# Layer 1's cumulated decays kept in DRAM by steps instead of by heads

### Which function is being tuned?

```python
def ssd_chunk_step(S, inp):
    x, dt, a, Bm, Cm = inp
    c = x.shape[1]
    acum = jnp.cumsum(a, axis=1)                      # cumulated decays, one per token and head
    causal = jnp.tril(jnp.ones((c, c), dtype=bool))[None, :, :, None, None]
    lmat = jnp.exp(jnp.where(causal, acum[:, :, None] - acum[:, None], -jnp.inf))
    cb = jnp.einsum('bign,bjgn->bijg', Cm, Bm)
    y = jnp.einsum('bijg,bijgr,bjgrp->bigrp', cb, lmat * dt[:, None], x)
    y = y + jnp.einsum('bign,bgrpn->bigrp', Cm, S) * jnp.exp(acum)[..., None]
    a_last = acum[:, -1]
    w = jnp.exp(a_last[:, None] - acum) * dt
    S = jnp.exp(a_last)[..., None, None] * S + jnp.einsum('bjgn,bjgr,bjgrp->bgrpn', Bm, w, x)
    return S, y
```

### Which lines change?

The decays lie in DRAM as [step, head, column] with 128 columns per step, where they lay as [head, all columns]. The store of group 0 becomes two transfers, step 0 and steps 1 to 4; that of group 1 remains one. The spread of a full step reads 8 heads times 128 columns that lie next to each other, 4 KB, for each partition, where it read 8 pieces of 512 B; step 0 still reads 8 pieces of 96 B. The waits for the store count one transfer more.

```diff
-    for name, shape in (("gq", [U, 7 * P, T]), ("sq", [U, 10 * P, T]), ("acd", [SH, T]), ("meta_rows", [NM, D]),
+    for name, shape in (("gq", [U, 7 * P, T]), ("sq", [U, 10 * P, T]), ("acd", [STEPS, SH, P]), ("meta_rows", [NM, D]),
...
     def store(self, sp, G):
         sp.wait_ge(self.scanned, G + 1)
-        c, n = GROUP_COL[G], GROUP_LEN[G]
-        sp.dma_start(self.d["acd"][:, c:c + n], self.room(G)[2]).then_inc(self.stored, 16)
+        ac, q = self.room(G)[2], GROUP_STEPS[G]
+        if G == 0:
+            sp.dma_start(self.d["acd"][0, :, 0:C0], ac[:, 0:C0]).then_inc(self.stored, 16)
+            ac, q = ac[:, C0:], q[1:]
+        sp.dma_start(self.d["acd"][q[0]:q[-1] + 1].rearrange("s h c -> h s c"),
+                     ac.rearrange("h (s c) -> h s c", c=P)).then_inc(self.stored, 16)
+
+    def all_stored(self, engine, G):
+
+        engine.wait_ge(self.stored, 16 * (G + 2))
...
-            sp.wait_ge(self.sizes.stored, 16 * (G + 1))
+            self.sizes.all_stored(sp, G)
...
-        sp.dma_start(self.decay(u, s), d["acd"][HPG * u:HPG * u + HPG, c:c + n].unsqueeze(0).to_broadcast(
+        sp.dma_start(self.decay(u, s), d["acd"][s, HPG * u:HPG * u + HPG, 0:n].unsqueeze(0).to_broadcast(
             [P, HPG, n])).then_inc(self.acb_in[e % 2], 16)
...
-            act.wait_ge(self.sizes.stored, 16 * (group_of(s) + 1))
+            self.sizes.all_stored(act, group_of(s))
```

### Where does the old version spend its time?

The page is one execution under the profiler, slowest core; times in us unless marked ns, Lnnn a source line. Parts: engine busy times, 40 slices in busy tenths (PEclk is TensorE's granted clock), DMA queues, the critical chain, the costliest instruction groups (busy, mean ns, idle before and its releaser), DMA issues. The chain is left out here.

```text
span 1590.0 us, 26072 instructions
## 1 busy us (share of the span) xinstructions
PE 1493.3 (94%) x8922; PEld 1254.9 (79%) x8922; DVE 1186.8 (75%) x2595; ACT 824.1 (52%) x1837; POOL 247.6 (16%) x430
## 2 busy tenths in 40 slices
PE   6999999899999989998999999989989999999985
PEld 5979787667888868898898988867768778787764
DVE  4555587957786897967887798985968777587785
ACT  4734353445555544546665665563636464645451
POOL 5010113001330200012111111120002210000012
PEclk9999999999999999999999999999999999999998
DMA  6464455345476542547864864853585685655651
GB/s 190 132 174 114 137 153 147 109 128 155 139 176 185 149 124 65 150 118 178 235 153 126 231 179 134 233 141 93 160 215 152 162 207 124 176 141 141 172 154 60
DMA packets 312190, 242.78 MB, mean 153 GB/s; under 512 B 32808, under 2 KB 283500, under 8 KB 311900
## 3 DMA queue, kind: packets, MB, share of 16 engines
q1 hardware_dynamic: 302140, 208.28, 48.4%
q0 software_dynamic: 9920, 32.84, 7.5%
HBM read 180.40 MB, written 64.97 MB: 154 GB/s over the span
## 5 line engine op out<-in xcount | busy, mean ns | idle before, releaser
L1438 PE MATMUL bank<-h,w 128*128 128x268 f32 (+1 forms) x4752 | 835.6, 330 | 26.8 <-ACT w L856 22.0
L1438 PEld LDWEIGHTS bank<-h,w 128*128 128x128 f32 x4752 | 700.3, 191 | 103.6 <-issue 32.9
L872 DVE TENSOR_TENSOR w<-w_raw,w 128x1024 fp32r<-128x1024 f32 x132 | 160.9, 1219 | 43.9 <-ACT w L856 43.3
L841 PE MATMUL bank<-s_w_out,s_yt_hi 128*128 128x512 f32 (+2 forms) x544 | 168.3, 399 | 3.2 <-DVE s_ys L2499 2.5
L856 ACT ACTIVATE w<-w_raw 128x1024 fp32r<-128x1024 f32 x132 | 138.7, 1051 | 18.7 <-DMA w_raw<-in_ssd_w_in_dram 18.6
L1516 DVE SCALAR_TENSOR_TENSOR conv<-before_conv,cw,conv 128x260 f32<-128x260 f32 (+2 forms) x216 | 125.3, 580 | 4.2
L841 PEld LDWEIGHTS bank<-s_w_out,s_yt_hi 128*128 128x128 f32 (+2 forms) x544 | 96.2, 180 | 30.1 <-issue 4.2
L841 PE MATMUL bank<-g_w_out,g_ot_hi 128*128 128x512 f32 (+2 forms) x288 | 97.7, 428 | 0.0
L841 PE MATMUL bank<-s_w_out,s_yt_lo 128*128 128x512 f32 x240 | 94.7, 395 | 0.0
L2288 ACT ACTIVATE s_decay<-s_decay,t_ac 128x128 f32<-128x128 f32 (+1 forms) x288 | 85.4, 379 | 1.2
L1920 DVE COPY_PREDICATED g_attn<-g_lmask,bank 128x128 f32<-128x128 int32 (+1 forms) x208 | 60.7, 292 | 32.6 <-PE bank L1902 24.4
(11 more groups left out here) (246 smaller groups left out, 2528.9 us busy)
## 6 DMA issues: line engine op xcount, KB each, us to landing
w_raw<-in_ssd_w_in_dram SPq DMA_DIRECT2D x80, 512.0 KB, 4.2
w_raw<-in_gla_w_in_dram SPq DMA_DIRECT2D x48, 512.0 KB, 4.0
s_decay<-kept_acd SPq DMA_DIRECT2D x32, 512.0 KB, 8.3
w_raw<-in_ssd_w_out_dram SPq DMA_DIRECT2D x30, 512.0 KB, 4.1
g_chunk<-kept_gq SPq DMA_DIRECT2D x32, 448.0 KB, 4.9
s_chunk<-kept_sq SPq DMA_DIRECT2D x32, 384.0 KB, 4.9
kept_sq<-stage SPq DMA_DIRECT2D x80, 134.0 KB, 4.3
kept_sq<-stage SPq DMA_DIRECT2D x40, 256.0 KB, 4.7
```

The source lines that it names most:

```text
L841: last = pe.matmul(bank[0:r, :], yt[a][:, k, 0:r], wo[:, b, 512 * half:512 * half + 512], start=(k + a + b == 0), stop=(k == tiles - 1 and ...
L872: dve.tensor_tensor(self.part(i, 1), self.raw(i), hi, ALU.subtract).then_inc(self.w_lo, 1)
L1438: last = pe.matmul(bank[:, 0:n], w[:, p.tile % 2, a, k, :], h[:, b, k, c:c + n], start=(i == 0), stop=(i == len(terms) - 1))
```

### What were the times without the change?

| | us |
|---|---|
| median of three | 1593.02 |
| the profiled execution's own time | 1591.7 |
| span of its profile | 1590.0 |
| TensorE matmuls busy | 1493.3 (94%) |
| VectorE busy | 1186.8 (75%) |
| ScalarE busy | 824.1 (52%) |
| GpSimd busy | 247.6 (16%) |
| queue of SyncE's transfers (q1), share of 16 engines | 48.4% |
| granted TensorE clock, mean share of full speed | 0.984 |

### What was predicted before the run?

TensorE was taken to bound the kernel; 1 to 3 us saved from waits behind the DMA, less perhaps half a microsecond for the split store, took 1593.0 to about 1591.5 us, range 1584 to 1598; within 0.3% had chance 0.59.

### What happened to the run time?

Run time went down by 0.83%.

The changed kernel takes 1581.44 us (median of six, 1579.39 to 1584.04); the kernel before, with more runs of it by then, 1594.64 (1591.62 to 1597.14). The ratio is 0.9917, 95% interval 0.9904 to 0.9930: 13 us faster, outside the predicted range. The two profiled executions have spans of 1590.0 and 1578.5 us, a difference of 11.5.

What follows compares the result with a forecast made beforehand.

Steps and rivals of the forecast that it cites:

- TensorE bounds the kernel, only waits that reach its matmuls count: Where the change acts TensorE is busy 205.30 of 210 us and 433.31 of 450; only waits reaching its matmuls matter.
- Both shapes of piece take the same time, so the spread's 8.3 us are mostly its queue: Weight loads of 512 B and 4 KB pieces land in 4.2 and 4.1 us; little expected from the spread itself.
- A tenth to a fifth of 25.2 us, passed on at half, 1 to 3 us: Saving from ScalarE's waits for spreads (6.6 us) and input weights (18.6 us), half of it reaching TensorE.
- the weights' waits went almost whole: Faster case beyond the bound: ScalarE's waits for weights nearly vanish, about 1584 us; faster by over 0.3% had chance 0.28.
- 128 partitions reading the same 4 KB may land some 4 us later: Slower case: the spread's 36 consumers wait for part of it, about 1600 us; slower had chance 0.13.
- The term for the split store: Extra issue for three store transfers instead of two, perhaps half a microsecond lost, issued long before it is read.

### Why was the prediction wrong?

**The main cause.** The kernel became 13 us faster (1594.64 to 1581.44 us, ratio 0.9917) because the 8 pieces that all 128 partitions read in a spread (the load that puts the decays of 8 heads on every partition) no longer lie in rows of 4192 B; the piece of 4 KB has little to do with it. With the new layout but 8 pieces of 512 B per partition, 1 KB apart, the kernel took 1582.45 us. With rows by heads it took 1616.03 us at 4096 B and 1584.72 at 4608, all the rest alike but for where the 24 columns of step 0 are kept. In rows of 4192 B the 8 pieces begin only 96 B further on in each next stretch of 4096 B, in rows of 4096 B at the same place, in rows of 4608 B 512 B further on. Take one spread, that of unit 3, step 3, and the 5 us that begin some 5 us after its issue: there the core's DMA moved 74 GB/s with rows of 4096 B, 85 with 4192, 229 with 4608, 322 with pieces 1 KB apart and 330 with one piece of 4 KB. That spread landed 11.0 us after its issue in the kernel before and 6.4 in the changed one, and the weights issued behind it after 13.5 and 7.6 us. The row length alone does not do it: with 8 pieces of 512 B from rows of 4192 B, but different ones for each partition, the old kernel took 1580.49 us.

**"TensorE bounds the kernel, only waits that reach its matmuls count": held.** Its busy time is 1493.3 us before and 1492.5 after. Of the 11.5 us between the two profiled executions, 8.4 lie at one place, behind the spread of unit 3, step 3: the matmuls' wait of 6.91 us for a weight tile that ScalarE could not yet round, and 1.5 us by which the next 18 matmuls ran longer at the lower clock (5.90 against 4.41 us; the granted clock fell to 0.50 while TensorE had nothing to do). With only the spread ahead of this place in the new layout, 1 of 36, the kernel took 1585.48 us, 8 to 9 us less than before; with all in the new layout but this one, 1588.34, and the wait was 6.9 us again. By these two runs the one place is worth 7 to 9 us and the other spreads together 4 to 6; where these arise was not isolated. In the two profiled executions the changed kernel is 2.2 us ahead when this spread is issued and gains 0.9 after the place. ScalarE's direct wait for spreads fell too (6.6 us to 1.0); how much of that reached the matmuls is not shown.

**"Both shapes of piece take the same time, so the spread's 8.3 us are mostly its queue": this step failed, in its second half.** The weight loads did show that pieces of 512 B and of 4 KB land alike (4.2 and 4.1 us), and the run with 8 near pieces (1582.45 us) bears out that the size counts for nothing that can be seen here. But the weights' pieces are different ones for each partition. From this it does not follow that 8 pieces read 128 times are as quick: the core's DMA moved 85 GB/s in the stretch of the old spread and over 300 in that of the new one. The prediction took the change for one of size, and had no term for the place in DRAM, which the same diff moves. The new layout took 2.0 of the typical spread's 8.3 us away, so most of these may be the queue, as the prediction said; at the one place that mattered it took away 4.6 of 11.0.

**"A tenth to a fifth of 25.2 us, passed on at half, 1 to 3 us": mis-sized by that step.** ScalarE's waits for input weights and for spreads fell from 25.2 us to 7.2, by 18.0, not by 2.5 to 5. The matmuls' wait for rounded weights fell from 15.7 to 8.0 us, by 7.7, so it was about the half that was assumed; the slower clock behind a wait came on top. The prediction had the time fall to 1584 us only if the weights' waits went almost whole; it fell below that with 6.2 of their 18.6 us left. The typical spread landed only 2.0 us sooner. That median hid the case that mattered, where ScalarE began on the weights behind the spread 17.2 us after the issue of the chunk, and then 10.2.

**"128 partitions reading the same 4 KB may land some 4 us later": did not happen.** They land 2.0 us sooner, and the core's DMA moved 330 GB/s meanwhile. The danger was real, but lay on the other side: the old layout had it. The term for the split store was right to be small: with only one spread in the new layout the kernel had the old store and an extra one (1585.48 us), and with only one spread in the old layout the new store and an extra one (1588.34); both followed the spread.

**What stays open.** Why a row length near 4096 B slows this spread, in the DRAM or on the way to it, no run shows. That pieces at one place modulo 4096 B share something is an inference from three row lengths and two nearer spacings; the three lengths leave the same remainders (0, 96 and 512 B) by 2048 B as by 4096 B, and no run tells the two apart. Whether the reads must be repeated is open too: in the run with different pieces for each partition they also fell on every place modulo 4096 B, and no run had different pieces all at one place. With pieces 4608 B apart the DMA still moved less than with near ones in the stretch of that spread (229 and 262 against 322 and 315 GB/s), so the distance may count a little for itself. The Trainium skill, "DMA: Bandwidth & Descriptors", section "Latency and other measured facts", tells of row lengths of 4 and 8 MiB at half the rate of 512 KiB, where 4 KiB more on 4 MiB restored it and 192 B more did not, and calls channel aliasing an inference. Those are far longer rows and no repeated reads; here 96 B more than 4096 was likewise not enough and 512 B was, by 85 and 229 GB/s.

### What carries over to other kernels?

When many partitions read the same few rows, look at the length of the row before the size of the piece: near 4096 B the spread was slow, and rows of 4608 B, with pieces of 512 B, gave 10 of the 13 us. Judge such a load by the GB/s in the microseconds in which it runs (here from 5 to 10 us after its issue), against a load of the same pieces without the repetition, and not by a landing time that includes its queue. Then look for the one place where something urgent is issued right behind it: the median landing of the 32 full spreads fell by 2.0 us, and ScalarE began 7 us sooner on the weights behind one of them.

### What did the runs show of the hardware?

Whether the DMA share is high does not say that much is moved: in the slow stretch it was 0.86 at 85 GB/s, with rows of 4096 B 0.25 at 74 GB/s, and in a good one 1.09 at 330. The share counts the time of the packets that begin in the stretch. Between 128 packets of 4 KB per spread and 1024 of 512 B no difference in time was found (1581.44 and 1582.45 us, with overlapping intervals), though the hardware queue's packets took 45.0% of 16 engines in one and 46.3% in the other. Behind a slow transfer the issue itself took longer: behind the old spread of unit 3, step 3 the issue of the second weight load took 3.91 us, behind the new one 1.82, and 3.15 with that spread alone put back to the old rows.
